# Key and value products of the samples on VectorE, two channel tiles in three rounds, and a last chunk taken group by group

### What does this kernel compute?

```python
xn = rms_norm(hp, norm_pre_mix[l])
q, k, v, gb, gc, hc = split_proj(xn @ w_in[l])       # D = 2048; k and v: 256 columns each
a = swa_prompt(q, k, v, attn_sinks[l], bias_band, mask_band)
u = gc * hc
c = gb * causal_conv(u_ext, conv_w[l], L)
mix = jnp.concatenate([a, c], axis=-1) @ w_out[l]
hp = hp + rms_norm(mix, norm_post_mix[l])
hp = hp + rms_norm(swiglu(rms_norm(hp, norm_pre_ffn[l]), w_gate[l], w_up[l], w_down[l]),
                   norm_post_ffn[l])
# the samples (hs) go through the same with swa_sample, against cache_k and cache_v
```

### What does the change do?

For keys and values, group C leaves TensorE. VectorE sums its products over all 16 channel tiles, 512 columns at a time, into two parts. The other six groups go by pairs of channel tiles: four groups of the first tile, four of the second, then A and B of both tiles side by side, in different rows of one PSUM bank. ScalarE copies that bank out unscaled; after one more chunk TensorE adds the two halves of A and B (a matmul with slices of the identity) and VectorE's parts (with `fold`) back into the bank, and ScalarE scales it. Separately, the down projection's sums are folded in two chunks earlier, and its last chunk is taken group by group, with the sums of squares between, each in a bank of its own.

```diff
+SUMMED_K[S_KV] = range(DEPTH[S_KV] // PER[S_KV])
...
 # ScalarE
                 done(act, S_KV)
+                nc.scalar.activation(zkv[:, 0], ps[:, 2], ACT.Copy).then_inc(kv_raw, 1)
                 act.wait_ge(kv_scale_ready, len(OWNS))
+                nc.scalar.activation(zkv[:, 1], ps[:, 3], ACT.Identity, scale=scale_of(N_PREV, 0)).then_inc(zkv_ready, 1)
+                act.wait_ge(kv_folded, 1)
                 nc.scalar.activation(zkv[0:3 * GN, 0], ps[0:3 * GN, 2], ACT.Identity, scale=kv_scale[0:3 * GN, 0:1]).then_inc(zkv_ready, 1)
-                nc.scalar.activation(zkv[:, 1], ps[:, 3], ACT.Identity, scale=scale_of(N_PREV, 0)).then_inc(zkv_ready, 1)
...
-                for g in OWNS:
-                    square_of_sums(S_DOWN, N_Y, g)
-                    root_of(N_Y, Y_SUM, g)
+                square_of_sums(S_DOWN, N_Y, A)
+                square_of_sums(S_DOWN, N_Y, B)
+                root_of(N_Y, Y_SUM[A], A)
+                square_of_sums(S_DOWN, N_Y, C)
+                root_of(N_Y, Y_SUM[B], B)
+                root_of(N_Y, Y_SUM[C], C)
...
 # TensorE
-                        if g == C and k == last and s_ in (S_OUT, S_DOWN):
+                        if g == C and k == (last if s_ == S_OUT else last - 2) and s_ in (S_OUT, S_DOWN):
                             folded_in(s_, False)
...
+            def kv_products(c):
+                last = DEPTH[S_KV] - 1
+                pe.wait_ge(landed[lead_of(c) % RING], landed_by(c))
...
+                for i in range(0, PER[S_KV], 2):
+                    k = (c - FIRST[S_KV]) * PER[S_KV] + i
+                    two = [slot_of(c)[:, (i + odd) * 2 * KV:(i + odd + 1) * 2 * KV] for odd in range(2)]
+                    for odd in range(2):
+                        for g in PREVS:
+                            nc.tensor.matmul(acc(S_KV, g), operand(S_KV, g, k + odd), two[odd], start=k + odd == 0, stop=k + odd == last)
+                    for odd in range(2):
+                        for g in (A, B):
+                            row = GN * (2 * odd + g)
+                            mm = nc.tensor.matmul(ps[row:row + GN, 2, 0:2 * KV], operand(S_KV, g, k + odd), two[odd],
+                                                  start=k == 0, stop=k + 1 == last)
+                mm.then_inc(chunk_used, 1)
+
+            def kv_folded_in():
+                pe.wait_ge(kv_raw, 1)
+                pe.wait_ge(filled, 5)
+                pe.wait_ge(summed, summed_by(FIRST[S_KV + 1] - 1))
+                for i in range(2):
+                    nc.tensor.matmul(ps[0:OWN, 2, 0:2 * KV], ident[:, OWN * i:OWN * i + OWN], zkv[:, 0], start=i == 0, stop=i == 1)
+                    mm = nc.tensor.matmul(ps[OWN:OWN + GN, 2, 0:2 * KV], fold[:, GN * i:GN * i + GN], part[S_KV][i][:],
+                                          start=i == 0, stop=i == 1)
+                mm.then_inc(kv_folded, 1)
...
+                    if c == CHUNKS - 1:
+                        break
+                    kv_products(c) if s_ == S_KV else products(c, OWNS)
...
+                    if c == E_KVF:                      # chunk 12, the first after keys and values
+                        kv_folded_in()
...
-                for g in OWNS:
-                    sum_squares(N_Y, Y_SUM, g)
+                products(CHUNKS - 1, (A,))
+                products(CHUNKS - 1, (B,))
+                sum_squares(N_Y, Y_SUM[A], A)
+                products(CHUNKS - 1, (C,))
+                sum_squares(N_Y, Y_SUM[B], B)
+                sum_squares(N_Y, Y_SUM[C], C)
...
 # VectorE: sums() goes over the channel tiles of a chunk, and
+                sums(S_KV, SUMMED_K[S_KV])
                 dve.wait_ge(kv_out, 1)
                 nc.vector.tensor_copy(kd[:, :, :, WINDOW], kv_sb[:, :, KEYS:T]).then_inc(k_new, 1)
...
-                for g in OWNS:
-                    gained(S_DOWN, N_Y, G_POST_FFN, g)
+                def finished(g):
                     inverse(N_Y, g)
-                    dve.wait_ge(zg_ready, 3 + g + 1)
                     nc.vector.scalar_tensor_tensor(out=y_sb[:, g], in0=zg[:, g], scalar=scale_of(N_Y, g), in1=hp[:, g],
                                                    op0=ALU.mult, op1=ALU.add).then_inc(y_ready, 1)
+                gained(S_DOWN, N_Y, G_POST_FFN, A)
+                gained(S_DOWN, N_Y, G_POST_FFN, B)
+                dve.wait_ge(zg_ready, 3 + B + 1)
+                finished(A)
+                gained(S_DOWN, N_Y, G_POST_FFN, C)
+                finished(B)
+                dve.wait_ge(zg_ready, 3 + C + 1)
+                finished(C)
```

More of the change, by code:

```diff
@@ L82 @@
 SUMMED_K[S_FF] = range(SKEW, 15, 2)
-SUMMED = [FIRST[s] + k for s in range(S_OUT, SETS) for k in SUMMED_K[s]]
+SUMMED = [FIRST[s] + k for s in sorted(SUMMED_K) for k in SUMMED_K[s]]
 H_TILE = [sum(FF_WIDTHS[:i]) * QUADS // P for i in range(len(FF_WIDTHS) + 1)]
@@ L126, in build_program @@
         part_a0, _ = place("part_a0", [P, SLOT], over_prevs)
+        part_k0, over = place("part_k0", [P, 2 * KV], over_prevs)
+        part_k1, over = place("part_k1", [P, 2 * KV], over)
+        assert over <= e
         mix, e = place("mix", [P, KT, 3 * GN], e)
@@ L188, in build_program @@
         part_b0, late = place("part_b0", [P, SLOT], late)
-        part = ((part_a0, part_a1), (part_b0, part_b1))
+        part = {s: ((part_a0, part_a1), (part_b0, part_b1))[(s - S_OUT) % 2] for s in range(S_OUT, SETS)}
+        part[S_KV] = part_k0, part_k1
         ps = ctx.enter_context(nc.psum_tensor("ps", [P, 8, 512], F32))
@@ L205, in build_program @@
         x_t, x_ready, xp_summed, xp_ready = sem("x_t"), sem("x_ready"), sem("xp_summed"), sem("xp_ready")
+        kv_raw, kv_folded = sem("kv_raw"), sem("kv_folded")
         kv_scale_ready, v_new_in = sem("kv_scale_ready"), sem("v_new_in")
@@ L266, in region @@
             if s == S_KV:
-                return pair + (g in PREVS), 0
+                return pair + 1, 0
             return (pair, g * n) if g < C else (pair + 1, 0)
@@ L273, in acc @@
             if s == S_KV:
-                i = PREVS.index(g) if g in PREVS else g
+                i = PREVS.index(g)
                 return ps[GN * i:GN * i + GN, bank, 0:2 * KV]
@@ L293, in landed_by, with part_of @@
             return 16 * sum(1 for i in LEADS if i <= c and i % RING == lead_of(c) % RING)
+        def part_of(s, t, at, n):
+            return part[s][t][:, at:at + n]
         def slot_of(c):
@@ L300, in summed_by @@
         def summed_by(c):
-            return NS * sum(1 for i in SUMMED if i <= c)
+            return NS * sum(PER[SET_OF[i]] for i in SUMMED if i <= c)
         def working(engine):
@@ L312, in build_program @@
         HP_BANK, H_BANK = (7, 1, 2), (0, 7, 0)
-        X_SUM, MIX_SUM, HP_SUM, Y_SUM = 3, 6, 0, 7
+        X_SUM, MIX_SUM, HP_SUM, Y_SUM = 3, 6, 0, (7, 0, 1)
         ASK_PREV, ASK_KC = 5, 2
         E_PREV, E_REL = 6, 7
+        E_KVF = 12
         E_QT, E_KVT, E_S, E_SD, E_P, E_PV, E_PD, E_PVD, E_UT, E_BT = 9, 13, 15, 18, 21, 25, 27, 29, 31, 37
@@ L401, in _ @@
                 pool.dma_start(v_cache, vc[:]).then_inc(stored, 16)
-                pool.wait_ge(zkv_ready, 1)
+                pool.wait_ge(zkv_ready, 2)
                 pool.dma_start(v_new[:], zkv[OWN:W, 0, KV:2 * KV]).then_inc(v_new_in, 16)
@@ L551, in region_free @@
                     pe.wait_ge(x_ready, g + 1)
[L552 to L556, removed]
                 elif s == S_C:
@@ L588, in folded_in @@
                 pe.wait_ge(filled, 5)
-                pe.wait_ge(summed, summed_by(FIRST[s + 1]))
+                pe.wait_ge(summed, summed_by(FIRST[s + 1] - 1))
                 for t in range(NS):
@@ L592, in folded_in @@
                         mm = nc.tensor.matmul(acc(s, C)[GN * j:GN * j + GN], fold[:, GN * t:GN * t + GN],
-                                              part[(s - S_OUT) % 2][t][:, j * n:j * n + n],
+                                              part_of(s, t, j * n, n),
                                               start=False, stop=closes and t == NS - 1)
@@ L634, in products @@
                                                           skip_group_check=shared)
-                        if k == last and g < C and s_ != S_KV:
+                        if k == last and g < C:
                             mm.then_inc(early_done, 1)
@@ L638, in products @@
                     mm.then_inc(chunk_used, 1)
+            def kv_products(c):
+                last = DEPTH[S_KV] - 1
+                pe.wait_ge(landed[lead_of(c) % RING], landed_by(c))
+                if c == FIRST[S_KV]:
+                    pe.wait_ge(root_ready, ROOTS[N_PREV])
+                    pe.wait_ge(xp_ready, 1)
+                for i in range(0, PER[S_KV], 2):
[19 more added lines that the diff above has]
+                mm.then_inc(kv_folded, 1)
             def hp_turned(g):
@@ L689, in _ @@
                         continue
-                    products(c, OWNS + (PREVS if s_ == S_KV else ()))
+                    if c == CHUNKS - 1:
```

(15 more changed lines are left out.)

### Where does the old version spend its time?

The page is one execution under the profiler, slowest core; times in us unless marked ns, Lnnn a source line. Parts: engine busy times, 40 slices in busy tenths (PEclk is TensorE's granted clock), DMA queues, the critical chain, the costliest instruction groups (busy, mean ns, idle before and its releaser), DMA issues.

```text
span 506.4 us, 11438 instructions; the slowest of 8 cores (446.5 to 506.4 us)
## 1 busy us (share of the span) xinstructions
PE 484.9 (96%) x5331; PEld 185.2 (37%) x5331; DVE 326.1 (64%) x227; ACT 48.8 (10%) x122; POOL 15.4 (3%) x29
## 2 busy tenths in 40 slices
PE   4969999999999999999999999999999999999995
PEld 3533346665643333323233232334444323222221
DVE  1040003511589047939969949969779799999943
ACT  3012012400020023010001010001000010000002
POOL 3000121000100000000000000000000000000000
PEclk9989999999999999999999999999999999999998
DMA  7999999999999997999999999999999999999951
GB/s 278 413 431 428 343 353 428 426 400 349 340 368 408 427 383 294 428 430 427 425 426 428 427 428 425 421 425 424 426 422 430 427 428 427 426 424 430 428 241 64
DMA packets 16319, 199.48 MB, mean 394 GB/s; under 512 B 2043, under 2 KB 2253, under 8 KB 3328
## 3 DMA queue, kind: packets, MB, share of 16 engines
q1 hardware_dynamic: 15120, 195.57, 93.5%
q0 software_dynamic: 1008, 2.96, 1.6%
q10 hardware_dynamic: 144, 0.22, 0.1%
HBM read 197.50 MB, written 1.50 MB: 393 GB/s over the span
## 4 chain that ended last, share of the span: by engine, by line
PE 75%; DMA 11%; DVE 8%; issue 6%; SPq 1%; ACT 0%
PE ps L632 62%; DMA ring<-in_weights 11%; DVE part_b L878 7%; PE ps L627 5%; PE ps L592 3%; PE ps L546 2%; SPq L352 1%; PE ps L772 0%; PE ps L756 0%; PE ps L761 0%; PE ps L734 0%; PE ps L603 0%; DVE y_sb L1015 0%; DVE zg L863 0%; DVE part_b L875 0%
## 5 line engine op out<-in xcount | busy, mean ns | idle before, releaser
L632 PE MATMUL ps<-ring,xf 128*32 128x512 f32 (+1 forms) x1976 | 197.3, 557 | 0.0
L632 PEld LDWEIGHTS ps<-ring,xf 128*32 128x32 f32 x1976 | 63.4, 110 | 127.4 <-issue 127.4
L632 PE MATMUL ps<-ring,h_op 128*32 128x512 f32 x896 | 98.8, 593 | 3.2 <-DMA ring<-in_weights 3.2
L632 PE MATMUL ps<-ring,xt 128*32 128x256 f32 x1536 | 88.9, 388 | 5.0 <-DMA ring<-in_weights 4.9
L878 DVE SCALAR_TENSOR_TENSOR part_b<-ring,h_op,part_b 128x2048 f32<-128x2048 f32 x38 | 86.2, 2347 | 0.0
L878 DVE SCALAR_TENSOR_TENSOR part_a<-ring,xf,part_a 128x2048 f32<-128x2048 f32 (+1 forms) x36 | 75.3, 2170 | 0.0
L878 DVE SCALAR_TENSOR_TENSOR part_b<-ring,xf,part_b 128x2048 f32<-128x2048 f32 (+1 forms) x34 | 70.9, 2161 | 0.0
L632 PEld LDWEIGHTS ps<-ring,xt 128*32 128x32 f32 x1536 | 49.6, 112 | 40.7 <-DMA ring<-in_weights 6.4
L632 PEld LDWEIGHTS ps<-ring,h_op 128*32 128x32 f32 x896 | 27.9, 110 | 71.6 <-issue 60.1
L632 PE MATMUL ps<-ring,mix 128*32 128x512 f32 x336 | 37.0, 593 | 0.0
L627 PE MATMUL ps<-ring,xt 128*32 128x512 f32 x224 | 27.9, 595 | 0.0
(11 more groups left out here) (143 smaller groups left out, 178.4 us busy)
## 6 DMA issues: line engine op xcount, KB each, us to landing
ring<-in_weights SPq DMA_DIRECT2D x76, 2048.0 KB, 15.8
ring<-in_narrow SPq DMA_DIRECT2D x16, 1536.0 KB, 12.1
ring<-in_weights SPq DMA_DIRECT2D x8, 1024.0 KB, 15.7
x_p<-in_x_prev SPq DMA_DIRECT2D x1, 1024.0 KB, 19.5
x_q<-in_x_in SPq DMA_DIRECT2D x1, 768.0 KB, 5.0
bias<-bias_rows POOLq DMA_DIRECT2D x2, 384.0 KB, 12.5
gain<-in_gains POOLq DMA_DIRECT2D x1, 768.0 KB, 21.5
out_y_q<-y_sb SPq DMA_DIRECT2D x3, 256.0 KB, 2.0
```

The costliest lines, as they stand in the source:

```text
L632: mm = nc.tensor.matmul(acc(s_, g)[GN * j:GN * j + GN], operand(s_, g, k), slot_of(c)[:, at:at + n], start=opens, stop=k == last and not ( ...
```

### How long did it take before?

| | |
|---|---|
| time, median of 3 | 508.19 us (507.92 to 508.78) |
| the profiled execution: its own time | 508.19 us |
| the profiled execution: span, slowest core | 506.4 us |
| spans of cores 1, 3, 5, 7 | 504.9, 504.7, 506.4, 504.8 us |
| TensorE matmul busy | 484.9 us (96%) |
| VectorE busy | 326.1 us (64%) |
| ScalarE busy | 48.8 us (10%) |
| moved by DMA | 199.48 MB, mean 394 GB/s |

### What was expected?

TensorE was taken to set the pace in the key and value stretch, with the weight ring full. 508.2 - 5.1 (6.9 saved, 1.7 for folding) - 0.6 at the end = 502.5 us, range 501.0 to 505.2 us.

### Did it help?

The edit saved 0.73% of the run time.

The changed kernel takes 504.87 us, median of 5 runs, against 508.36 us for the kernel before on the same chip. The ratio is 0.9927, with a 95% interval of 0.9910 to 0.9944: 3.7 us faster (2.8 to 4.6). The forecast was 502.5 us with a range of 501.0 to 505.2 us. So the direction held and the time lies inside the range, but 2.4 us above the forecast. The ratio is taken from four of the five runs: in the fifth (512.5 us) the cores of one die were granted less clock (0.973 and 0.975) than in the others (0.989 to 0.997).

The account below looks back on a forecast made before the run.

Parts of the forecast that it names:

- the term for folding in: Key and value part on TensorE: folding in costs two rounds more, 1.7 us, leaving net 5.1 us saved.
- TensorE sets the pace where the change acts: Key and value stretch: TensorE bounds the kernel; its gain before 202.6 us moves the end earlier by as much.
- a full ring: Key and value stretch: weight stream falls to 344 GB/s, against 426 GB/s from 240 to 480 us.
- Two tiles in three rounds save 6.9 us: Key and value products on TensorE: 27.4 us becomes 20.6 us for eight pairs of tiles, 6.9 us saved.
- VectorE's 32 sums end between 62.6 and 65.8 us: Key and value part: sums at 0.65 to 0.75 us each, TensorE asks about 65.4 us; next to no wait.
- The feared way to a slower kernel: VectorE sums cost about 1.0 us each, TensorE stands 8.5 us before folding, end at 511 us; slower 0.05.
- Taking the last chunk group by group gives 0.6 us at the end: Kernel's end: two groups' sums of squares overlap with the last products, the last group's chain stays; 0.6 us saved.

Follow-up runs that it names:

- the end part alone: Only down's sums folded two chunks earlier and the last chunk group by group, sums of squares in own banks, on the kernel before: 507.91 us, ratio 1.0008.

### Why the direction was right and the forecast gain too large

The forecast was 502.5 us, with a range of 501.0 to 505.2 us. The main cause of the measured outcome: TensorE does the key and value products of 16 channel tiles in 24 rounds instead of 32, which saves 6.7 us, and pays 3.8 us to fold the halves and VectorE's parts in. (A round is up to four matmuls side by side in the array's four column groups, 0.86 us for 512 columns of float32.) The net 2.9 us moves the end, because TensorE works without a gap from 32 us to beyond 390 us and the weight stream depends on it until about 200 us (293 GB/s from 190 to 202.6 us, 426 GB/s from 240 to 480 us). Another 0.5 us comes from the end. The sum by these traces is 508.2 - 6.7 + 3.8 - 0.5 = 504.8 us; 504.87 us was measured, a ratio of 0.9927 (0.9910 to 0.9944). That lies 0.3 us inside the range. The mechanism of the gain held, but the term for folding in was less than half of what it measured, and the forecast named no way in which it could grow; that the range still held is in part luck.

The steps of the forecast, one by one:

- *TensorE sets the pace where the change acts, and a gain there comes out at the end one for one.* Right. The transposes of keys and values came 2.9 us sooner, the last landing of weights that TensorE waits for 2.8 us sooner, both counted from the start of the key and value products. When folding was made 2.2 us shorter in a further run, the landing came 2.0 us sooner and the kernel took 502.86 us instead of 504.87 us. The forecast read a full ring from the stream's 344 GB/s in that stretch; the DMA share was 1.00 there, so the better evidence is that SyncE waited up to 14.9 us for a slot that TensorE held.
- *Two tiles in three rounds save 6.9 us.* Right, by 0.2 us: from the start of the set to the next set's start, less the 0.81 us of query transposes in it, 27.6 us before (69.71 - 41.32 - 0.81, where 69.71 us is the start of the transposes of keys and values, 75.03 us, less 5.32 us for two chunks) and 20.9 us after (62.90 - 41.22 - 0.81). That is 6.7 us.
- *Folding in is two rounds more, 1.7 us.* This is the step that failed. Folding in is four matmuls: two identity matmuls, 64 columns wide, that add the halves of groups A and B (the core's own 64 tokens), and two, 32 columns wide, that add VectorE's parts. It took 3.8 us (from the end of the products at 62.90 us to the transposes at 72.04 us are 9.14 us, less 5.32 us for two chunks of products). The forecast counted the two widths side by side, as matmuls of 32 columns run beside each other. The trace has their starts about 1.0 us apart, one behind another. With the identity matmuls cut to 32 columns folding took 1.6 us and the kernel 502.86 us (ratio 0.9895, 0.9877 to 0.9914); with all of them 64 columns wide folding took 1.9 us and the kernel 503.08 us (0.9904, 0.9886 to 0.9922). Both are near the 502.5 us forecast. Of the 2.1 us missed here, 1.7 us are the two rounds that did not overlap. Most of the rest (0.4 us) goes with the switches of width: starts lie 0.97 to 1.01 us apart where a matmul's two records take 0.86 us. The Trainium skill, page "TensorEngine Tiling (Array Packing)", section "Tiling Modes", states: "Changing tiling mode (not just tile) drains the TensorE". It lists 128×64 and 128×32 as different configurations. The trace agrees: no overlap between the two widths, and 0.11 to 0.15 us more than the records at each switch.
- *VectorE's 32 sums end between 62.6 and 65.8 us, and TensorE asks at 65.4 us.* Right, just ahead of the good end: they ended at 62.34 us, 0.665 us apart (19.95 us for 30), and the folding began at 65.42 us. With 8 of the 32 sums the kernel took 504.66 us (ratio 0.9929, 0.9911 to 0.9947), as with all of them. The feared way to a slower kernel, sums of 1.0 us each, did not come.
- *Taking the last chunk group by group gives 0.6 us at the end.* Nearly right. From the last landing that TensorE waits for to the end of the last add, 16.74 us became 16.22 us. The forecast saw why it isn't more: the second group's scaled add (498.82 us) lies between the third group's gain product and its own reciprocal (499.49 us). With the end part alone the time was 1.0008 of before (0.9986 to 1.0030), which does not resolve half a microsecond, so this half microsecond rests on the traces: 16.21 us for the same stretch in that run.

### What carries over to other kernels?

When matmuls are meant to run side by side in the array's column groups, give all of them the same width, if need be by cutting a wide one in two: six matmuls of 32 columns took 1.6 us where four of mixed width took 3.8 us. Look at the tile column of the rows (128\*64 beside 128\*32) and at the starts, before you count rounds. In a kernel like this one, which streams weights through a ring that is full, time saved on the pacing engine before the last stretch in which the stream is throttled shows at the end nearly whole; work given to an engine that is idle cost nothing here: it ended 3 us before it was asked for, and taking three quarters of it away gave no time back.

### What did the runs show of the hardware?

The granted clock made the slowest core. In every trace of these kernels a working core starts the key and value products either at 39.1 to 39.9 us or at 41.1 to 41.8 us, and keeps the difference: before, cores 1, 3 and 7 had their last landing at 485.4 to 485.6 us and ended at 504.7 to 504.9 us, core 5 had it at 487.1 us and ended at 506.4 us. TensorE's timeline on these two kinds of core, in the kernel before, shows where the time goes. Core 1, then core 5 (48 records of query products a line; the bracket is the wait ahead of it):

```profile
27.54 4.48 PE L632 MATMUL ps<-ring,xt 128*32 128x256 f32 x48 [3.13 <-DMA ring<-in_weights]
32.29 2.80 PE L632 MATMUL ps<-ring,xt 128*32 128x256 f32 x48 [0.27 <-DMA ring<-in_weights]
```

```profile
27.50 2.80 PE L632 MATMUL ps<-ring,xt 128*32 128x256 f32 x48 [2.80 <-DMA ring<-in_weights]
32.39 4.48 PE L632 MATMUL ps<-ring,xt 128*32 128x256 f32 x48 [2.10 <-DMA ring<-in_weights]
```

The windows of these two stretches, core 1 and then core 5 (the third figure from the right is the granted clock):

```profile
27.00:32.00 5.00, 4.46 (x48) 2.15 (x48) 3.02 (x2) 1.91 (x1) 0.00 (x0) 0.66 1.01 429
32.00:37.00 5.00, 4.73 (x86) 2.82 (x86) 1.62 (x7) 0.26 (x1) 0.00 (x0) 1.00 1.01 429
```

```profile
27.00:32.00 5.00, 2.80 (x48) 1.46 (x48) 3.02 (x2) 1.91 (x1) 0.00 (x0) 1.00 1.00 426
32.00:37.00 5.00, 4.61 (x50) 2.30 (x50) 0.98 (x1) 0.00 (x0) 0.00 (x0) 0.66 1.01 426
```

Both cores waited for weights around these products, and both were granted the lower of the two clocks (1.2 instead of 2.4 GHz) for part of one stretch. Its 48 records then took 4.48 us instead of 2.80 us. On core 1 this was the stretch ahead of a wait: the next weights landed at 32.3 us anyway, so the slow products only used up the wait, which shrank to 0.27 us. On core 5 it was the next stretch, behind which TensorE never waits again before the key and value products, so the 1.7 us stayed until the end. Which stretch is hit differs from core to core and from run to run; on core 1 of the changed kernel both took 2.80 us. Spans of different kernels are therefore best compared from the same point, here the start of the key and value products.
